# Un-normalised first products, page numbers ahead of weight loads, half products around small turnings, and a reordered start

## What was changed

Four parts.

1. *Norms.* VectorE first writes `xn = xT * weight`; the inverse root is spread into a buffer `inv_b` of its own. Three products per norm (`in` 0 to 2; `fg` 0, `fu` 0, `fg` 1) run on those un-normalised tiles, and their results are multiplied by `inv_b`. The tiles are rescaled in place, four after half of the third product and four after all of it. The sum of squares stands behind the first product, the spread behind the second. At the router all of `routerP` is un-normalised, and the token rows are scaled when they leave PSUM.
2. *Pages.* A fill's 16 page numbers are read in advance, on the SyncE queue ahead of the weight loads that precede it; the copy `win_out` is issued later.
3. *Attention.* `rest` products are cut in parts (4 + 4, 6 + 2 blocks) around small transposes, and some move; VectorE does `pair_norm(m + 1)` ahead of `pair_out(m)` for two pairs.
4. *Start.* Tokens, the 8 norm columns and the first 8 blocks of weights are loaded first, constants and other parameters behind them.

```diff
+                product(("in", l, 0), KD, lambda k: weighted_tile(l, 0, k))
                 rms_sum(l, 0)
-                product(("in", l, 0), KD, xn_tile)
+                product(("in", l, 1), KD, lambda k: xn[:, k, :])
+                rms_spread(l, 0)
+                last_raw_product(("in", l, 2))
+                product(("in", l, 3), KD, lambda k: normed_tile(l, 0, k))
...
+            def inverse_root(l, which):
                 dve.wait_ge(*released(("ss", l, which)))
                 V.reciprocal(std_q, std_q).then_inc(S["inv_ready"], 1)
                 dve.wait_ge(*filled(("ssb", l, which)))
+                V.tensor_copy(inv_b, bank_of(("ssb", l, which))[:, 0:T]).then_inc(free(("ssb", l, which)), 1)
...
+            def scaled(key, out):
+                dve.wait_ge(*filled(key))
+                V.tensor_tensor(out, bank_of(key)[:, 0:T], inv_b, ALU.mult).then_inc(free(key), 1)
+            def normed(l, which, last_raw):
+                dve.wait_ge(S["raw_used"], 2 * l + which + 1)
                 for k in range(KD):
-                    V.scalar_tensor_tensor(xn[:, k, :], xT[:, k, :], PR(l, w, k), ps[:, 0:T], ALU.mult, ALU.mult)\
-                        .then_inc(S["xn_ready"], 1)
+                    if k == KD // 2:
+                        dve.wait_ge(*filled(last_raw))
+                    V.tensor_tensor(xn[:, k, :], xn[:, k, :], inv_b, ALU.mult).then_inc(S["xn_ready"], 1)
...
+            rms_sum(DEPTH - 1, 1)
             ps, done = bank(("routerP",))
             for k in range(KD):
-                pe.wait_ge(S["xn_ready"], KD * (2 * DEPTH - 1) + k + 1)
...
+            rms_spread(DEPTH - 1, 1)
+            turn_tokens(0)
...
                 compress(0, (0, 1))
+                rest_part(3, 0, 4)
                 pe.wait_ge(S["vcT_ready"], 3 * l + 2)
...
+                rest_part(3, 4, KD)
                 pe.wait_ge(S["vtok_ready"], l + 1)
...
-                    rest(12 + 5 * hf)
+                    rest_part(12 + 5 * hf, 0, 6)
...
+                    rest_part(12 + 5 * hf, 6, KD)
                     pe.wait_ge(S["ptc_ready"], it + 1)
...
-            sp.dma_start(cst[:, 0:FIRST_CONST], consts[:, 0:FIRST_CONST]).then_inc(S["const_in"], 16)
             for n in range(2):
                 sp.dma_start(xT_[:, n * 4 * T:(n + 1) * 4 * T], xT_in[:, n * 4 * T:(n + 1) * 4 * T]).then_inc(S[("x_in0", "x_in1")[n]], 16)
-            sp.dma_start(par[:, :], params).then_inc(S["par_in"], 16)
+            sp.dma_start(par[:, 0:KD], params[:, 0:KD]).then_inc(S["norm_in"], 16)
...
+            sp.dma_start(wring[:, 0:KD * P], wstream[0][:, 0:KD * P]).then_inc(S["first_in"], 16)
+            sp.dma_start(wring[:, KD * P:SLOTF], wstream[0][:, KD * P:SLOTF]).then_inc(w_full[0], 16)
+            sp.dma_start(cst[:, 0:FIRST_CONST], consts[:, 0:FIRST_CONST]).then_inc(S["const_in"], 16)
+            sp.dma_start(par[:, KD:], params[:, KD:]).then_inc(S["par_in"], 16)
...
+                if upto - RING > at:
+                    weights(at, upto - RING)
+                    at = upto - RING
+                numbers = page_numbers(sp, f)
                 if upto > at:
                     weights(at, upto)
                     at = upto
-                page_fill(sp, f, back_key)
+                page_fill(sp, f, back_key, numbers)
```

More of the change, by code:

```diff
@@ L425, in frees, with page_numbers, page_fill @@
                     "slc0": ("Os", l, hf, 1), "slc1": ("Os", l, hf, 1), "win": ("Os", l, hf, 2)}[what]
-        def page_fill(eng, f, back_key):
+        def page_numbers(eng, f):
+            l, hf, what = f
+            first = (hf * HALF + 2 * int(what[3])) * NPG
+            return [eng.value_load(ptab[0:1, first + n:first + n + 1], min_val=0, max_val=cmp_pages.shape[0] // DEPTH - 1)
+                    for n in range(AHEAD)]
+        def page_fill(eng, f, back_key, numbers):
             l, hf, what = f
@@ L431, in page_fill @@
             src = cmp_pages if what[:3] == "cmp" else slc_pages
[L432 to L441, removed]
+            if back_key:
+                eng.wait_ge(*filled(back_key))
+            for n, page in enumerate(numbers):
+                at = page_slot(f) + n * 2 * P
+                eng.dma_start(pages[:, at:at + 2 * P],
+                              src[bass.ds(page + l * n_pool, 1), :, :].rearrange("a p n -> (a p) n")).then_inc(fill_at[f][1], 16)
         block = ctx.enter_context(nc.Block())
@@ L467, in wblock @@
                 release = None
+                if n == KD:
+                    pe.wait_ge(w_full[0], 16)
                 if s != last_slot[0]:
-                    pe.wait_ge(w_full[s % RING], 16 * (s // RING + 1))
+                    if n == 0:
+                        pe.wait_ge(S["first_in"], 16)
+                    else:
+                        pe.wait_ge(w_full[s % RING], 16 * (s // RING + 1))
                     if s > 0:
@@ L510, in rms_sum, with rms_spread, weighted_tile, normed_tile @@
                 strip_sums(("ss", l, which), KD, C("ones")[:, 0:QT], square)
+            def rms_spread(l, which):
                 pe.wait_ge(S["inv_ready"], 3 * l + 2 * which + 1)
                 spread(("ssb", l, which), std_q)
-            def normed_tile(k):
-                pe.wait_ge(S["xn_ready"], KD + k + 1)
+            def weighted_tile(l, which, k):
+                pe.wait_ge(S["xw_ready"], KD * (2 * l + which) + k + 1)
                 return xn[:, k, :]
+            def normed_tile(l, which, k):
+                pe.wait_ge(S["xn_ready"], KD * (2 * l + which) + k + 1)
+                return xn[:, k, :]
+            def last_raw_product(key):
+                ps, done = bank(key)
+                for k in range(KD):
+                    wb, release = wblock()
+                    mm = nc.tensor.matmul(ps[:, 0:T], wb, xn[:, k, :], start=(k == 0), stop=(k == KD - 1))
+                    if release is not None:
+                        assert k not in (KD // 2 - 1, KD - 1)
+                        mm.then_inc(release, 1)
+                    if k == KD // 2 - 1:
+                        mm.then_inc(S["raw_used"], 1)
+                mm.then_inc(done, 1)
             ident = C("ident")
-            pe.wait_ge(S["const_in"], 16)
             for l in range(DEPTH):
+                product(("in", l, 0), KD, lambda k: weighted_tile(l, 0, k))
+                if l == 0:
+                    pe.wait_ge(S["const_in"], 16)
                 rms_sum(l, 0)
-                def xn_tile(k):
-                    pe.wait_ge(S["xn_ready"], KD * 2 * l + k + 1)
-                    return xn[:, k, :]
-                product(("in", l, 0), KD, xn_tile)
+                product(("in", l, 1), KD, lambda k: xn[:, k, :])
+                rms_spread(l, 0)
+                last_raw_product(("in", l, 2))
+                product(("in", l, 3), KD, lambda k: normed_tile(l, 0, k))
                 ps, done = bank(("smallP", l))
@@ L534, in _ @@
                 mm.then_inc(done, 1)
-                product(("in", l, 1), KD, lambda k: xn[:, k, :])
+                product(("in", l, 4), KD, lambda k: xn[:, k, :])
                 if l == 0:
@@ L542, in _ @@
                 mm.then_inc(done, 1)
-                for i in range(2, 5):
-                    product(("in", l, i), KD, lambda k: xn[:, k, :])
                 for i in range(5, 8):
@@ L564, in rest, with rest_part @@
                     product(("rest", l, i), KD, lambda k: xn[:, k, :])
-                def rest_half(i, half):
+                def rest_part(i, k0, k1):
                     key = ("rest", l, i)
-                    if half == 0:
+                    if k0 == 0:
                         bank(key)
-                    for k in range(4 * half, 4 * half + 4):
+                    for k in range(k0, k1):
                         wb, release = wblock()
@@ L575, in rest_half @@
                             mm.then_inc(release, 1)
-                    if half == 1:
+                    if k1 == KD:
                         mm.then_inc(bank_full[use_of[key] % 8], 1)
@@ L692, in _ @@
                     if m in CMP1_KIND:
-                        for i in BEFORE_C[m]:
-                            rest(i)
+                        if m == 1:
+                            rest_part(5, 4, KD)
                         compress(1, (CMP1_KIND[m],))
@@ L698, in _ @@
                     pair_transposes(m)
+                    if m == 0:
+                        rest_part(5, 0, 4)
                     for i in BEFORE_O[m]:
@@ L913, in _ @@
                     product(("o", l, m), KD, merged_tile if m == 0 else lambda k: merged[:, k, :])
-                rms_sum(l, 1)
                 if l == 0:
-                    for f in range(NFD):
-                        product(("fg", f), KD, normed_tile if f == 0 else lambda k: xn[:, k, :])
+                    product(("fg", 0), KD, lambda k: weighted_tile(l, 1, k))
+                    rms_sum(l, 1)
+                    product(("fu", 0), KD, lambda k: xn[:, k, :])
+                    rms_spread(l, 1)
```

(124 more changed lines are left out.)

32 lines of the change are left out of this document (17 added, 15 removed).

## The program it belongs to

```python
for l in range(DEPTH):
    yp, ... = mix(rms_norm(xp, norm_mix[l]), pos_p, zero_rows, ...)
    xp = xp + yp
    past = cache_nsa_pages[l, page_table].reshape(bd, past_len, 4, N_KV, HEAD_DIM)
    ys, ... = mix(rms_norm(xs, norm_mix[l]), pos_s, past, ...)
    xs = xs + ys
    ffn = swiglu(w_gate, w_up, w_down) if l == 0 else moe_swiglu(router, ...)
    xp = xp + ffn(rms_norm(xp, norm_ffn[l]))
    xs = xs + ffn(rms_norm(xs, norm_ffn[l]))
```

## Baseline

| | |
|---|---|
| median of three runs | 2019.91 us (2019.78 to 2021.28) |
| the profiled execution | 2022.84 us, span 2021.0 us |
| TensorE matmul busy | 1972.8 us (98%) |
| VectorE, ScalarE, GpSimd busy | 461.4, 297.6, 143.7 us |
| line 481, products | 39% of the chain that ended last |
| line 1004, expert passes | 36% of the chain that ended last |
| granted TensorE clock, mean | 0.992 |

### Profiler output for the unedited kernel

One profiled execution on the slowest core, in us unless ns is written; L12 is line 12 of the kernel. 1 busy time (PEld: TensorE's weight loads), 2 busy tenths in 40 slices (PEclk: granted clock), 3 DMA queues, 4 the chain that ended last, 5 costly groups with the idle time before them and its releaser, 6 DMA issues.

```text
span 2021.0 us, 40322 instructions
## 1 busy us (share of the span) xinstructions
PE 1972.8 (98%) x17106; PEld 1415.5 (70%) x17106; DVE 461.4 (23%) x1187; ACT 297.6 (15%) x741; POOL 143.7 (7%) x246
## 2 busy tenths in 40 slices
PE   8999999999999999999999999999999999999996
PEld 6876677777777778767777566777767675646573
DVE  2343474210000133436531310010100100101011
ACT  2353122100000123522211100000000000000000
POOL 2210112000000010120000300000000000000000
PEclk9999999999999999999999999999999999999998
DMA  8845644464433364463333599999999999999996
GB/s 311 318 144 185 213 166 169 146 227 161 140 128 143 116 228 156 168 209 126 130 126 125 216 417 419 411 419 412 417 418 413 420 411 421 409 421 410 416 420 247
DMA packets 99833, 553.25 MB, mean 274 GB/s; under 512 B 13712, under 2 KB 30128, under 8 KB 40912
## 3 DMA queue, kind: packets, MB, share of 16 engines
q1 hardware_dynamic: 84144, 491.96, 62.0%
q0 software_dynamic: 12720, 48.97, 6.9%
q10 hardware_dynamic: 2800, 9.83, 1.3%
HBM read 532.08 MB, written 24.89 MB: 276 GB/s over the span
## 4 chain that ended last, share of the span: by engine, by line
PE 86%; issue 8%; DVE 3%; SPq 1%; DMA 1%; ACT 0%; POOL 0%; DVEq 0%; POOLq 0%; ACTq 0%
PE bank L481 39%; PE bank L1004 36%; PE bank L629 3%; PE bank L684 1%; PE bank L672 1%; SPq L434 1%; SPq L440 1%; PE bank L573 1%; DMA pages<-in_slc_pages 1%; PE bank L659 1%; DVE tmp L1816 0%; PE bank L751 0%; PE bank L819 0%; PE bank L971 0%; PE bank L887 0%
## 5 line engine op out<-in xcount | busy, mean ns | idle before, releaser
L1004 PE MATMUL bank<-wring,phase_region 128*32 128x512 f32 (+2 forms) x10112 | 867.7, 506 | 0.0
L1004 PEld LDWEIGHTS bank<-wring,phase_region 128*32 128x32 f32 x10112 | 570.4, 110 | 297.2 <-issue 143.7
L481 PE MATMUL bank<-xn,wring 128*128 128x288 f32 x2432 | 612.0, 410 | 2.6 <-DVE xn L1557 2.1
L481 PEld LDWEIGHTS bank<-xn,wring 128*128 128x128 f32 x2432 | 459.6, 191 | 136.9 <-issue 11.5
L481 PE MATMUL bank<-phase_region,wring 128*128 128x288 f32 x608 | 148.0, 406 | 0.6 <-DVE phase_region L1984 0.6
L2096 DVE TENSOR_TENSOR tmp<-phase_region,bank 128x512 f32<-128x512 f32 (+1 forms) x48 | 28.6, 596 | 504.5 <-PE bank L1004 504.5
L481 PEld LDWEIGHTS bank<-phase_region,wring 128*128 128x128 f32 x608 | 115.4, 190 | 32.9 <-DVE phase_region L1984 1.1
L1236 ACT ACTIVATE phase_region<-bank 128x512 f32<-128x512 f32 (+12 forms) x130 | 56.0, 469 | 436.9 <-PE bank L1004 296.4
L1513 ACT ACTIVATE phase_region<-bank 128x512 f32<-128x512 f32 (+1 forms) x48 | 26.1, 544 | 530.6 <-PE bank L1004 530.6
L2109 DVE COPY phase_region<-bank 32x256 f32<-32x256 f32 x32 | 13.5, 420 | 263.0 <-PE bank L1004 262.7
L629 PE MATMUL bank<-pages,wring 128*64 128x128 f32 (+1 forms) x1024 | 59.0, 276 | 0.0
(11 more groups left out here) (338 smaller groups left out, 1154.8 us busy)
## 6 DMA issues: line engine op xcount, KB each, us to landing
wring<-in_wstream SPq DMA_DIRECT2D x449, 1024.0 KB, 8.5
y_rows<-phase_region ACTq DMA_DIRECT2D x25, 384.0 KB, 7.4
pages<-in_cmp_pages POOLq DMA_DIRECT2D x64, 128.0 KB, 3.9
pages<-in_cmp_pages SPq DMA_DIRECT2D x64, 128.0 KB, 3.9
pages<-in_slc_pages SPq DMA_DIRECT2D x64, 128.0 KB, 4.5
pages<-in_slc_pages POOLq DMA_DIRECT2D x64, 128.0 KB, 4.6
out_win_keep<-in_win_rows POOLq DMA_DIRECT2D x2, 4064.0 KB, 26.6
pages<-in_win_kT POOLq DMA_DIRECT2D x4, 1024.0 KB, 5.3
```

Of the source, the lines that this page charges most:

```text
L481: mm = nc.tensor.matmul(ps[:, 0:width], wb, rhs(k), start=(k == 0), stop=(k == n - 1))
L1004: mm = nc.tensor.matmul(ps[QT * q:QT * q + QT, out0:out0 + n], lhsT, wring[:, a:a + n], start=start, stop=stop)
```

## Measured

Change in run time: -1.1%.

The changed kernel takes 1998.67 us (median of four runs, 1997.93 to 2001.59), against 2020.6 us for the kernel before on the same chip: a ratio of 0.9891, with a 95% interval of 0.9879 to 0.9902. It is 21.9 us faster.

The account below looks back on a forecast made before the run. TensorE, busy for 98% of the span, was taken to bound the kernel, so only waits and the start could be won. Start 4, norms 4, router 2.8 and attention 4 sum to 14.8 us: 2005 us, range 1999 to 2012.

Parts of the forecast that it names:

- Attention, forecast 4 us: In attention, divided and moved products win 4 us of about 10 us of small waits, while half products thin cover elsewhere.
- Start, forecast 4 us: At the kernel's start, the first weighted product starts near 7.5 us, still cold, with tokens and half a weight block loaded first; 4 us.
- The other norms, forecast 4 us: At two norms beyond the start, products on un-normalised tiles cover waits for reciprocal and normalised tiles; about 2 us each.
- my strongest way to the other side: VectorE late with eight rescaled tiles at three places, about 3.5 us each, only the start won: about 2026 us; slower 0.03.
- Router, forecast 2.8 us: At the router, matmuls that crawled behind the normalisation go ahead of it; the next step comes about 2.8 us earlier.
- Page numbers, forecast at most about 1 us: Reading page numbers ahead is worth at most about 1 us, since TensorE hardly waits for pages.

## Review

### Why the prediction was wrong

I forecast 2005 us, 14.8 us won, with a range of 1999 to 2012; 1998.67 us was measured, 21.9 us won. The direction held, and so did the mechanisms that I named. Two terms of the sum had the wrong size, in opposite ways: the start gave less, and attention gave more, because its waits cost more time than their own length. That the total came within 0.4 us of the range's end is luck, since the two errors partly cancel.

**The main cause.** Two things of similar size made the kernel faster, and the one that I had sized at 4 us was worth two to three times that. Cutting and moving products in attention, with the earlier `pair_norm`, took the kernel before from 2023.21 to 2014.31 us when added alone (8.9 us between the medians; 10.7 by the ratio of 0.9947, interval 7 to 14). With that part alone undone the changed kernel took 2010.91 us, so the un-normalised products at the norms and the router, the start and the page numbers together were worth 12.3 us between the medians (14.8 by the ratio of 0.9927, interval 11 to 18).

**Attention, forecast 4 us: the term that failed.** I counted small waits of about 10 us in all and took 4 as won, since half products "thin the cover elsewhere". That cost at most 3.1 us: with the part alone, five groups of waits worth 8.3 us vanished, and the new ones are 1.2 us on ScalarE and 1.9 us on pages. The second part, TensorE's clock, I had left out of the sum altogether. Behind the waits of the old order the granted clock was 0.50, the lower of its two levels (1.2 of 2.4 GHz). In the kernel before, layer 0 (stretch, length; PE busy, PEld, DVE, ACT, POOL; granted clock; DMA share; GB/s):

```profile
151.00:152.00 1.00, 0.79 (x16) 0.69 (x14) 0.93 (x4) 0.00 (x0) 0.91 (x3) 1.00 1.15 396
152.00:153.00 1.00, 0.40 (x4) 0.41 (x4) 0.93 (x4) 0.00 (x0) 0.88 (x2) 1.00 0.98 345
153.00:154.00 1.00, 0.64 (x5) 0.40 (x4) 0.97 (x4) 0.60 (x1) 0.00 (x0) 0.68 1.06 350
154.00:155.00 1.00, 1.00 (x5) 0.86 (x4) 0.28 (x2) 0.23 (x1) 0.00 (x0) 0.50 1.11 363
155.00:156.00 1.00, 1.00 (x4) 0.71 (x3) 0.00 (x0) 0.98 (x3) 0.00 (x0) 0.50 1.05 342
156.00:157.00 1.00, 1.00 (x4) 0.79 (x3) 0.00 (x0) 0.99 (x3) 0.00 (x0) 0.61 1.13 389
```

The shortfalls from 1.00 add up to 1.7 us of full-speed time, over 3.4 us at half clock. The work there shows it (timeline, start and length in us):

```profile
152.60 0.66 PE L672 MATMUL bank<-cst,phase_region 128*128 128x128 f32 x4 [0.81 <-DVE phase_region L1636]
153.61 1.12 PE L672 MATMUL bank<-cst,phase_region 128*128 128x128 f32 x4 [0.36 <-DVE phase_region L1636]
154.52 5.16 PE L481 MATMUL bank<-xn,wring 128*128 128x288 f32 x16
```

The same transposes take 0.66 us (the row ahead of the drop) and the same product 4.04 us (the changed kernel, at 148.95 us) at full clock. So 0.46 us on the transposes and 1.12 us on the product, 1.6 us in all, were lost. The Trainium skill's page "TensorE: Matmul & The Clock Gate", section "Terms", puts the penalty at the time spent at the lower clock times one minus its ratio; that gives an estimate of 3.4 x 0.5 = 1.7 us, and the trace agrees. The attention of the kernel before has three such stretches, two behind the waits of line 672 and one, at 771.2 us, behind two waits of 0.5 and 0.6 us for ScalarE; with the whole old order put back into the changed kernel there were three, in the kernel before with the page part alone two. With the new order there were none in the changed kernel, none with the attention part alone, none with the page part undone and none with the norm columns on another queue. Between the traces, the two attention stages are 12.2 us shorter when the part is added alone and 12.6 us longer when it is taken out: 5.1 by the clock (three times 1.7), 5.6 and 6.3 by TensorE's idle time in them, and a rest of 1.2 to 1.5 us in its busy time that nothing here explains. VectorE's order of `pair_norm` is nearly half of it: put back alone, it brought back 2.9 us of waits and one stretch, and made the stages 2.4 and 3.4 us longer, too little to show in the time (2002.34 us). That the waits bring the stretches is borne out by their place, and not by every case: in that kernel the same waits came back in both layers, the half clock in layer 1 alone.

**Start, forecast 4 us: over-sized.** I had the first product start near 7.5 us and a gain of 4 us. It started at 9.22 us, waiting for the first eight blocks of weights, 3.6 us earlier than before and not 5.3. It took 7.01 us, with nothing run on TensorE before it (6.10 us in the kernel before, where the sums of squares ran first). And the sum of squares and the spread, which had filled the time ahead of it, now stand behind it with about 2 us (1.21 and 1.01). So 0.5 us of lead was left at the first compression (74.25 for 74.72 us). The first product's length varies from trace to trace: in two other kernels with the same start it took 5.73 and 5.80 us, and the first compression came at 72.98 and 73.24 us. Nor was much more to be had: starting the product 0.84 us earlier, with the 4 KB load of norm columns on ScalarE's queue, gave a lead of 2.1 us at the second product, most of it from a shorter first product, and nothing in the total (1998.96 us). TensorE then waited 2.3 us for VectorE, whose reciprocal follows the rotation of queries and keys, ran on at half clock, and came to the first compression 2.2 us later than in the changed kernel.

**The other norms, forecast 4 us: right.** The stage that holds the dense feed-forward's norm and layer 1's first norm went from 514.93 to 510.29 us, 4.6 us, and the waits for reciprocal and tiles (4.6 and 2.1 us before, at these norms, the start and the router together) vanished. VectorE was not late with rescaled tiles, my strongest way to the other side: no wait of TensorE names them.

**Router, forecast 2.8 us: slightly under.** The stage to the expert passes went from 216.70 to 212.95 us, 3.75 us, although the clock was at 0.50 for longer there: 10.2 us, for 6.8 before (twice the shortfall from 1.00 in each).

**Page numbers, forecast at most about 1 us: not contradicted, not settled.** Alone on the kernel before they gave a ratio of 0.9995 (0.9985 to 1.0004), 1.1 us between the medians, which may be nothing and may be 3 us.

What stays open is what the page numbers are worth beside the other parts. The attention stages of the two traces differ by 17.2 us, of which the attention part accounts for 12.2 to 12.6. The rest goes with the page numbers: with those undone in the changed kernel the two stages were 4.6 us longer, 3.2 of it in waits. The time of that kernel, 2000.84 us, a ratio of 0.9882 to the kernel before for the changed kernel's 0.9891, shows no loss. Half-clock stretches, each worth 1.7 us, fall in other places from trace to trace: in the stage with the two norms, the kernel before, the one with the attention part alone and the one with the page numbers alone run the same code, with none, two and one of them. So single traces can't close this.

### What to carry to other kernels

Where TensorE is 98% busy, the list of its waits is a lower bound for what covering them brings: look at the granted clock in the few microseconds behind each wait as well, and count the shortfall (here 5.1 us beside some 6 us of idle time). Dividing and moving work that fills a gap, 6 + 2 or 4 + 4 blocks around two small dependent steps, and preparing the next pair on VectorE ahead of the last one's output, added no busy time to TensorE here and removed 8.3 us of listed waits for 3.1 us of new ones; 2.9 of the 8.3 go with VectorE's order alone. An earlier start is worth only what the next cross-engine chain leaves: here that slack was about 1 us, and going past it cost 2.2 us, by a wait and a half-clock stretch behind it. Work that is moved from ahead of the first product to behind it, here about 2 us, comes off the gain.

### What the runs showed of the hardware that was not expected

- Waits of under 1 us came before a stretch at half clock: in the kernel before, 0.81 and 0.36 us in line 672 stood ahead of the drop at 153.4 us, with TensorE busy for 0.79, 0.40 and 0.64 us of the three microseconds around them. The same waits without a drop occurred too: with VectorE's old order put back, 0.80 and 0.36 us in layer 0, and the product behind them took 4.04 us.
- At the start the granted-clock column reads 1.00 while the changed kernel's first product takes 7.01 us for 4.15; three to four matmul records fall in each microsecond there, as at 0.50 in the attention, for five to six at 1.00. The column can't be relied on at the start of these traces. The same first product took 5.73 to 7.01 us in four traces with the same start code.
- In the changed kernel, 4 KB of norm columns, queued between tokens and weights, stand where transfers fall from 419 GB/s to 245 and 152 in the two microseconds from 5 us. With that load on ScalarE's queue the rates from 5 us were 362, 225 and 266 GB/s, so part of the dip was not its doing; and of the 0.84 us by which the first product then started earlier, 0.47 is the time that the small load's issue had taken on SyncE.
